# A mixture-of-experts layer: another numbering of the 128 slots of a unit

## The chip, the cores and the metric

The kernel runs on one core of a Trainium2 chip. The metric is the device time of one execution in microseconds (us), less is better. The engines are TensorE (PE; its weight loads are PEld), VectorE (DVE), ScalarE (ACT), GpSimd (POOL) and SyncE (SP). Sixteen DMA engines serve the transfers that SP and POOL issue.

## The reference, cut to what matters

One layer works on 384 tokens of width 1024. It is a token mixer (attention and a recurrent scan) and after it a mixture of experts, on which the change works:

```python
scores = jax.nn.sigmoid((x2 @ p['router_w']).astype(f32))
biased = scores + p['router_b'].astype(f32)
...  # 4 of 8 groups of experts, then
_, eidx = lax.top_k(jnp.where(emask > 0, biased, -jnp.inf), TOP_K)      # TOP_K = 6 of 64
wsel = wsel / jnp.sum(wsel, axis=-1, keepdims=True) * ROUTED_SCALE
...
def expert(acc, e):
    wg, wu, wd, ge = e
    y = (jax.nn.silu(x2 @ wg) * (x2 @ wu)) @ wd
    return acc + ge[:, None] * y, None
```

So there are 384 x 6 = 2304 pairs of a token and an expert, 36 for an expert on average. An expert has 2 MiB of weights for its first product (w13) and 1 MiB for its second (wd), 64 experts 192 MiB.

## The kernel before, in words

**Stages.** Up to about 520 us the kernel does the modulation, the mixer and its output. Then DVE computes the routing while PE does the shared expert. After it PE works through 38 units of expert work, and at the end the six rows of each token are read back, summed, normalised and written out.

**Units.** A unit is one pass over 128 rows (the 128 partitions). 12 units hold one expert each: experts 0 to 3, whose lists are made by a matmul early (the static units), and the 8 of the other experts that have most tokens. 26 units hold two experts, one in rows 0 to 63 and one in rows 64 to 127. The experts beyond the first four are ranked by their number of tokens, and unit by unit three paired units and one single one follow each other, 7 experts in four units. On this input the reference's own routing gives these counts (of the single units, and of paired ones as first + second): 23, 71, 23, 28, then 53+31, 47+31, 47+30, 92, 47+30, 47+28, 46+27, 74, 46+27, 46+26, 45+26, 61, 45+26, 44+25, 44+24, 59, 44+24, 43+22, 42+21, 59, 41+21, 40+20, 38+19, 56, 38+19, 37+16, 36+16, 55, 34+15, 34+14, 34+11, 55, 34+10, 33+4. Units are numbered from 0 in this order.

**Slots.** A token's place among the tokens of its expert (`pos`, counted from 0 in PSUM bank 7) is its row in the unit. DVE turns it into an address in a list in HBM (`slot_lists`, one entry of 16 bytes for each of 128 x 38 slots): `pmain = pos * 38 + base`. `base` is the unit's column, and for the second expert of a pair 64 rows more. What exceeds a unit's room is sent to other addresses (`pover`). The result is picked for each of a token's six choices (`sel`, `oht`, `dest`), cast to integers (`desti`), and POOL writes the 18 groups of 128 entries with indirect DMAs (L634), reads all lists back in one DMA (L639, `lists`) and goes on to gathers. A list is filled from its first slot on, so a unit's used rows are contiguous from row 0, and from row 64.

**Gather and scatter.** For unit n POOL issues a gather of rows of `h2_scratch` (4096 bytes each) into one of four buffers `xg` (L615), three units ahead, and after the unit a scatter of its rows to `expert_rows` (L622). Slots without a token have an index out of bounds, and no row is moved for them. So the rows moved are 2304 in each direction. The three first gathers take the static lists; the one of unit 3 stands in POOL's queue behind the 18 writes of lists and the read of L639, and PE needs it in `tokens_t(3)`.

**Weights.** SP loads w13 (L471) and wd (L477) of each expert into five slots. A load waits for the step that used the slot last (`gu_ps`, `dn_ps`). These waits and the order of SP's queue set how far loads run ahead. PE's order in a step is: first product of unit n (`up_step`), transposes of the tokens of unit n+1, second product of unit n-1 (`down_step`), transposes of unit n.

**The table of constants.** `c_route` holds `row + 1` in its first 128 columns (`iota1`). For the static units DVE compares it with `pos + 1` and so makes the matrices that put a token into its row (L1329).

Of the kernel before, what the change touches and what calls it, by code (L numbers as in the profile page):

```python
# [8 lines left out]
I32 = mybir.dt.int32  # L9
U32 = mybir.dt.uint32  # L10
ALU = mybir.AluOpType
# [3 lines left out]
P = 128  # L15
D = 1024
KC = D // P
TT = 3
# [9 lines left out]
E_N = 64  # L28
# [10 lines left out]
N_UNIT = N_SINGLE + N_PAIR  # L39
# [128 lines left out]
def rep(ap, n):  # L168

    return ap.unsqueeze(1).to_broadcast([ap.shape[0], n, ap.shape[1]])  # L170
# [7 lines left out]
def program(nc, A, O):  # L178
    ctx = ExitStack()
    with ctx:  # L180
# [5 lines left out]
        def sem(name):  # L186
            if name not in names:
                names[name] = ctx.enter_context(nc.semaphore(name))
            return names[name]
# [12 lines left out]
        def cst(n):  # L202
            o, w = OFF_C[n]
            return const[:, o:o + w]
# [8 lines left out]
        def sm(at, n=1):  # L213
            return small[:, at:at + n]
# [103 lines left out]
        def te(at):  # L318
            return ar(at, 192).rearrange("p (t e) -> p t e", t=TT)

        oht = ar(39600, 384).rearrange("p (k e) -> p k e", k=TOP_K)
        pover, csum, scores, biased = te(39984), te(40176), te(40368), te(40560)
# [19 lines left out]
        rec = sm(492, 72).bitcast(I32).rearrange("p (k w) -> p k w", w=4)  # L342
# [6 lines left out]
        def rk(at, n, parts=P):  # L349
            return early[0:parts, 3072 + at:3072 + at + n]  # L350
# [3 lines left out]
        base, cap, rcol, place = rk(196, E_N), rk(260, E_N), rk(324, 1, E_N), rk(326, E_N, E_N)  # L354
        expert_at = rk(390, E_N, 1).bitcast(I32)
        pmain, pdif = (a.rearrange("p (t e) -> p t e", t=TT) for a in (rk(456, 192), rk(648, 192)))
# [4 lines left out]
        def cc(at, n=1):  # L361
            return col[:, at:at + n]
# [4 lines left out]
        def unit_list(m):  # L367
            return slist[:, m, :] if m < N_STATIC else lists[:, UNITS[m][0], :]

        win = A["w_in"].rearrange("(p c) n -> p c n", c=KC)  # L370
        w_chunk = [ar(chunk_at[i], KC * P * n).rearrange("p (c n) -> p c n", c=KC)
                   for i, (_, n) in enumerate(CHUNKS)]

        def by(eng, out, in0, in1):
# [580 lines left out]
        def _(dve):  # L955
            n_own = [0]

            def own(ins):

                n_own[0] += 1  # L960
                ins.then_inc(sem("dve_own"), 1)
                dve.wait_ge(sem("dve_own"), n_own[0])
# [37 lines left out]
            for s in range(2):  # L1000
                dve.tensor_copy(mcol[:, 0, s, :].rearrange("p (h k) -> p h k", h=2), mt[:, s, 0])
                ins = dve.scalar_tensor_tensor(out=Acol[:, s, :].rearrange("p (h k) -> p h k", h=2), in0=mt[:, s, 1],
                                               scalar=1.0, in1=g4, op0=ALU.add, op1=ALU.mult)
# [52 lines left out]
            for j in range(9):  # L1056
                dve.wait_ge(sem("hb_ps"), j + 1)
                b = ps[:, 2 + j % 6, 0:T]
                if j < 5:
                    ins = dve.scalar_tensor_tensor(out=raw[:, j, :], in0=raw[:, j, :],  # L1060
                                                   scalar=cc(C_QG if j < 4 else C_KG), in1=b,
                                                   op0=ALU.mult, op1=ALU.mult)
                else:
                    ins = dve.scalar_tensor_tensor(out=kkb[:, j - 5, :], in0=zs[:, j - 1, :],
                                                   scalar=cc(C_KK + j - 5), in1=b, op0=ALU.mult, op1=ALU.mult)
# [68 lines left out]
            for p in range(3):  # L1134
# [64 lines left out]
                if p < 2:  # L1199
                    for d in range(2):  # L1200
# [8 lines left out]
                        for j in range(4):  # L1209
                            k = 3 * (4 * d + j) + blk  # L1210
                            ins = dve.scalar_tensor_tensor(out=Sp[d][:, j, :], in0=src[:, j, :],
                                                           scalar=scE[:, k:k + 1], in1=cst("blk"),
                                                           op0=ALU.mult, op1=ALU.mult)
# [19 lines left out]
            for t in range(TT):  # L1233
# [7 lines left out]
                                              scalar=ry[:, t:t + 1], in1=MB[:, 0, s, :], op0=ALU.mult,  # L1241
                                              op1=ALU.mult), "y_ev")
# [4 lines left out]
                                             in1=MB[:, 1, s, :], op0=ALU.mult, op1=ALU.mult))  # L1247
# [55 lines left out]
            for t in range(TT):  # L1303
# [19 lines left out]
            pos = ps[:, 7, 0:TT * E_N].rearrange("p (t e) -> p t e", t=TT)  # L1323
            dve.wait_ge(sem("pos_ps"), 1)
            own(dve.scalar_tensor_tensor(out=p1, in0=pos[:, :, 0:N_STATIC], scalar=1.0, in1=emask[:, :, 0:N_STATIC],
                                         op0=ALU.add, op1=ALU.mult))
            for s in range(N_STATIC):
                for t in range(TT):
# [11 lines left out]
                                         op0=ALU.mult, op1=ALU.add))  # L1340
            own(dve.scalar_tensor_tensor(out=keyc, in0=ps[0:E_N, 0, 256:257], scalar=64.0,
                                         in1=ranks_c[0:E_N, 64:65], op0=ALU.mult, op1=ALU.add))
# [12 lines left out]
            tokens_t(0)  # L1355

            own(dve.tensor_tensor(pdif, pos, rep(cap, TT), ALU.subtract))
            own(dve.scalar_tensor_tensor(out=pmain, in0=pos, scalar=float(N_UNIT), in1=rep(base, TT),
                                         op0=ALU.mult, op1=ALU.add))
            own(dve.scalar_tensor_tensor(out=pover, in0=pdif, scalar=float(E_N), in1=rep(iota, TT),  # L1360
                                         op0=ALU.mult, op1=ALU.add))
            own(dve.tensor_scalar(pdif, pdif, -0.5, None, ALU.is_gt))
            own(dve.scalar_tensor_tensor(out=pover, in0=pover, scalar=float(OVER), in1=pmain,
                                         op0=ALU.add, op1=ALU.subtract))
# [619 lines left out]
def host_layout(inputs):  # L1984
# [24 lines left out]
    def by_column(v):  # L2009
# [23 lines left out]
    rec = np.zeros((P, TT, TOP_K, 4), np.int32)  # L2033
    token = np.arange(T, dtype=np.int32).reshape(TT, P).T
    rec[..., 0] = token[:, :, None] * TOP_K + np.arange(TOP_K, dtype=np.int32)
    rec[..., 1] = token[:, :, None]
    row = np.arange(P, dtype=np.float32)
    tile = np.arange(TT, dtype=np.float32)
    choice = np.arange(TOP_K, dtype=np.float32)
    a["c_route"] = np.concatenate([  # L2040
        np.tile(row + 1, (P, 1)), np.tile(row[:E_N], (P, 1)), rec.reshape(P, -1).view(np.float32),
        np.tile((TOP_K * tile[:, None] + choice + 1).reshape(1, -1), (P, 1)),
        (TOP_K * (P * tile[None, :] + row[:, None]) - TOP_K * tile - 1)], 1).astype(np.float32)
    vals = np.zeros((P, TT, N_STATIC, 4), np.float32)
# [33 lines left out]
```

## Time and profile before

| | us |
|---|---|
| median of 3 runs | 1185.87 |
| lowest and highest of them | 1174.51, 1187.16 |
| the profiled execution, its own time | 1189.08 |
| its span | 1187.2 |

| engine | busy us | share of the span |
|---|---|---|
| PE | 970.4 | 82% |
| DVE | 386.8 | 33% |
| ACT | 221.4 | 19% |
| POOL | 167.8 | 14% |
| DMA queue of SP | | 56.9% of 16 engines |
| DMA queue of POOL | | 4.4% of 16 engines |

The mean granted clock of TensorE is 0.895. The span is the profiled execution without 1.9 us around it. The shares are means over stages with different limits, and the stage of the units, from about 597 us to 1141 us, has its own.

### The profile page before, as it was taken

To read this page: it belongs to the slowest core of one execution; us is meant where nothing else is said; L and a number is where in the kernel's file an instruction comes from. 1 tells how busy PE (TensorE), PEld (TensorE's weight loads), DVE (VectorE), ACT (ScalarE), POOL (GpSimd) and SP (SyncE) were. 2 spreads that over 40 slices of the span, in tenths; PEclk is the share of its full clock that TensorE was granted. 3 is DMA by queue.
4 is the path that set the end of the run, shared out by engine and by line. 5 is a ranking of instruction groups with operands and counts; after the bars stand their busy time and mean duration, and the time that the engine had idled before them with its cause. 6 is when DMAs were issued, how large, how long until landed. Compare 5 with 4: busy or idle time off the path is not lost. (4 is left out here: it accounts for less than half of the span.)

```text
span 1187.2 us, 16692 instructions
## 1 busy us (share of the span) xinstructions
PE 970.4 (82%) x6687; PEld 524.9 (44%) x6687; DVE 386.8 (33%) x783; ACT 221.4 (19%) x445; POOL 167.8 (14%) x172
## 2 busy tenths in 40 slices
PE   5799998456999999999969979696978887878820
PEld 1455453134898888455433434242323333333300
DVE  0332396785454544455211101010111111101137
ACT  2212411323314131230101111010111111111101
POOL 0000000820105000001611111111101011111000
PEclk9899997769999868998989989898989988989875
DMA  9972610000032201742679999999999999999545
GB/s 374 397 293 87 233 36 1 5 0 1 4 114 81 75 3 49 289 158 107 238 274 367 422 425 423 419 419 390 416 373 413 380 381 389 394 397 374 197 186 233
DMA packets 48462, 291.32 MB, mean 245 GB/s; under 512 B 13504, under 2 KB 14160, under 8 KB 27760
## 3 DMA queue, kind: packets, MB, share of 16 engines
q1 hardware_dynamic: 36528, 270.72, 56.9%
q0 software_dynamic: 11856, 19.52, 4.4%
q8 instruction: 54, 0.88, 0.3%
q14 instruction: 24, 0.20, 0.0%
HBM read 287.64 MB, written 24.00 MB: 263 GB/s over the span
## 5 line engine op out<-in xcount | busy, mean ns | idle before, releaser
L1430 PE MATMUL ps<-arena 64*64 64x32 f32 (+9 forms) x5568 | 782.7, 385 | 98.7 <-DMA arena<-in_w 74.3
L1430 PEld LDWEIGHTS ps<-arena 64*64 64x64 f32 (+3 forms) x5568 | 392.8, 165 | 432.3 <-issue 353.7
L1255 DVE TENSOR_TENSOR arena<-arena,ps 128x256 f32<-128x256 f32 x41 | 17.3, 421 | 365.6 <-ACT arena L887 365.6
L1433 PE MATMUL ps<-const,arena 128*128 128x128 f32 x553 | 100.8, 317 | 42.0 <-DVE arena L1106 28.9
L1433 PEld LDWEIGHTS ps<-const,arena 128*128 128x128 f32 x553 | 75.4, 181 | 99.8 <-issue 75.3
L887 ACT ACTIVATE arena<-ps 128x256 f32<-128x256 f32 x41 | 15.7, 384 | 351.8 <-PE ps L1430 351.8
L622 POOL DMA_INDIRECT expert_rows<-modrow,arena x19 | 19.0, 1002 | 228.2 <-DVE modrow L1273 228.2
L622 POOL DMA_INDIRECT expert_rows<-arena x19 | 19.1, 1007 | 226.8 <-DVE arena L1273 207.9
L1022 DVE SCALAR_TENSOR_TENSOR arena<-ps,col,arena 128x127 f32<-128x127 f32 (+1 forms) x60 | 25.0, 416 | 61.6 <-ACT arena L717 60.0
L1430 PE MATMUL ps<-arena,small 128*32 128x512 f32 x192 | 29.4, 696 | 14.6 <-DMA arena<-in_w_ada 14.6
L576 POOL TENSOR_TENSOR arena<-arena,const 128x512 f32<-128x512 f32 x12 | 15.0, 1274 | 126.1 <-ACT arena L798 126.1
L1273 DVE TENSOR_SCALAR modrow<-ps,arena 128x512 f32<-128x512 f32 x19 | 14.3, 751 | 56.3 <-PE ps L1430 56.3
L1273 DVE TENSOR_SCALAR arena<-ps,arena 128x512 f32<-128x512 f32 x19 | 14.3, 751 | 55.9 <-PE ps L1430 55.9
L1262 DVE COPY arena<-ps 128x512 f32<-128x512 f32 x38 | 26.3, 692 | 18.8 <-PE ps L1433 18.3
L549 POOL DMA_DIRECT2D mod_scratch<-modrow x8 | 4.3, 550 | 182.5 <-DVE modrow L984 182.5
L1430 PE MATMUL ps<-arena,early 64*128 64x384 f32 (+3 forms) x64 | 26.1, 550 | 4.7 <-DVE arena L1077 2.4
L893 ACT ACTIVATE arena<-ps 128x512 f32<-128x512 f32 x38 | 22.7, 598 | 36.1 <-PE ps L1433 36.1
L804 ACT ACTIVATE arena<-ps 128x512 f32<-128x512 f32 x36 | 21.3, 596 | 35.1 <-PE ps L1433 35.1
L1405 DVE TENSOR_TENSOR arena<-arena 128x1024 f32<-128x1024 f32 x18 | 22.1, 1225 | 15.7 <-DMA arena<-expert_rows 15.2
L1433 PEld LDWEIGHTS ps<-const,adarow 128*128 128x128 f32 x160 | 20.0, 191 | 12.7 <-issue 12.1
L376 POOL TENSOR_TENSOR arena<-arena 128x384 f32<-128x384 f32 x24 | 25.0, 1077 | 0.1
L615 POOL DMA_INDIRECT adarow<-h_scratch,arena x20 | 20.5, 1026 | 28.2 <-DVE arena L1336 19.3
(224 smaller groups left out, 601.8 us busy)
## 6 DMA issues: line engine op xcount, KB each, us to landing
arena<-in_w SPq DMA_DIRECT2D x64, 2048.0 KB, 28.1
arena<-in_wd SPq DMA_DIRECT2D x64, 1024.0 KB, 28.7
arena<-in_w_ada SPq DMA_DIRECT2D x24, 1024.0 KB, 10.5
arena<-expert_rows SPq DMA_DIRECT2D x6, 1536.0 KB, 17.4
arena<-in_w_in SPq DMA_DIRECT2D x3, 2560.0 KB, 21.8
arena<-mod_scratch SPq DMA_DIRECT2D x8, 512.0 KB, 8.9
arena<-in_w_in SPq DMA_DIRECT2D x1, 3072.0 KB, 25.8
arena<-in_w_out SPq DMA_DIRECT2D x1, 2048.0 KB, 9.6
```

What stands on the lines that cost most here:

```text
L376: return eng.tensor_tensor(out.rearrange("p (b t) -> p b t", b=3), in0.rearrange("p (b t) -> p b t", b=3), in1, ALU.mult)
L615: pool.indirect_dma_start(out=xg[n % 4], out_offset=None, in_=h2_d, in_offset=bass.IndirectOffsetOnAxis(ap=unit_list(n)[:, 1:2], axis=0), ...
L622: pool.indirect_dma_start(out=yk_d, out_offset=bass.IndirectOffsetOnAxis(ap=unit_list(n)[:, 0:1], axis=0), in_=yb[n % 2], in_offset=None, ...
L804: act.activation(Y[d].rearrange("p j h t -> p (j h t)"), ps[:, d, :], ACT.Copy).then_inc(sem("t_ev"), 1)
L893: act.activation(xgT[m % 2][:, 4:8, :].rearrange("p c t -> p (c t)"), ps[:, 1, :], ACT.Copy).then_inc(sem("xta"), 1)
L1022: ins = dve.scalar_tensor_tensor(out=zs[:, j, a:e], in0=b[:, a + off:e + off], scalar=cc(m + j), in1=zs[:, j, a:e], op0=ALU.mult, op1=ALU.add)
L1255: dve.tensor_tensor(hid[n % 2], sgl[n % 2], ps[:, 2 + n % 2, FF:2 * FF], ALU.mult).then_inc(sem("hid"), 1)
L1262: dve.tensor_copy(xgT[m % 2][:, 0:4, :].rearrange("p c t -> p (c t)"), ps[:, 0, :]).then_inc(sem("xtv"), 1)
L1273: dve.tensor_scalar(yb[m % 2][:, 0:512], ps[:, 5, :], unit_list(m)[:, 2:3].bitcast(F32), None, ALU.mult).then_inc(sem("yv"), 1)
L1405: ins = dve.tensor_tensor(ysh[:, t, :], ysh[:, t, :], yk[t][:, k * D:(k + 1) * D], ALU.add)
L1430: return pe.matmul(out, lhsT, rhs, start=start, stop=stop, skip_group_check=True)
L1433: return pe.transpose(out, in_, ident[0:n, 0:n])
```

## The change: rows of a unit in steps of eight

The slot of place `pos` is no longer row `pos`. With a = pos div 8 and b = pos mod 8, for places below 64, it is row a + 8 b: places 0 to 7 lie in rows 0, 8, 16 to 56, places 8 to 15 in rows 1, 9 to 57, and so on. Places 64 to 127 of a single unit follow the same pattern from row 64 on, and the second expert of a pair has its 64 places in rows 64 to 127 in the same pattern. For the static units the constant `iota1` is permuted in the same way, with no instruction. For the others DVE computes 8 pos - 63 a (+ 56 from place 64 on), with a = pos shifted right by 3.

```diff
             own(dve.tensor_tensor(pdif, pos, rep(cap, TT), ALU.subtract))
-            own(dve.scalar_tensor_tensor(out=pmain, in0=pos, scalar=float(N_UNIT), in1=rep(base, TT),
+
+            posi, digit = biased.bitcast(I32), pover
+            own(dve.tensor_copy(posi, pos))
+            own(dve.tensor_scalar(posi, posi, 3, None, ALU.logical_shift_right))
+            own(dve.tensor_copy(digit, posi))
+            own(dve.tensor_scalar(biased, digit, 7.5, 56.0, ALU.is_gt, ALU.mult))
+            own(dve.scalar_tensor_tensor(out=biased, in0=digit, scalar=-63.0, in1=biased, op0=ALU.mult, op1=ALU.add))
+            own(dve.scalar_tensor_tensor(out=pmain, in0=pos, scalar=8.0, in1=biased, op0=ALU.mult, op1=ALU.add))
+            own(dve.scalar_tensor_tensor(out=pmain, in0=pmain, scalar=float(N_UNIT), in1=rep(base, TT),
                                          op0=ALU.mult, op1=ALU.add))
...
     row = np.arange(P, dtype=np.float32)
+
+    place = row.reshape(2, 8, 8).transpose(0, 2, 1).reshape(-1)
...
-        np.tile(row + 1, (P, 1)), np.tile(row[:E_N], (P, 1)), rec.reshape(P, -1).view(np.float32),
+        np.tile(place + 1, (P, 1)), np.tile(row[:E_N], (P, 1)), rec.reshape(P, -1).view(np.float32),
```

DVE's instructions in the routing, from the difference of places and caps to the sum that gives `posx` (`early` holds `pmain` and `pdif`, `arena` the scratch tiles, `ps` is PSUM). Before:

```order
396 L1357 TENSOR_TENSOR early<-ps,early 128x192
397 L1358 SCALAR_TENSOR_TENSOR early<-ps,early 128x192
398 L1360 SCALAR_TENSOR_TENSOR arena<-early,small 128x192
399 L1362 TENSOR_SCALAR early<-early 128x192
400 L1363 SCALAR_TENSOR_TENSOR arena<-arena,early 128x192
401 L1365 TENSOR_TENSOR arena<-arena,early 128x192
402 L1366 TENSOR_TENSOR arena<-early,arena 128x192
```

With the change the same stretch of DVE's queue is:

```order
396 L1357 TENSOR_TENSOR early<-ps,early 128x192
397 L1360 CAST arena<-ps 128x192
398 L1361 TENSOR_SCALAR arena<-arena 128x192
399 L1362 CAST arena<-arena 128x192
400 L1363 TENSOR_SCALAR arena<-arena 128x192
401 L1364 SCALAR_TENSOR_TENSOR arena<-arena 128x192
402 L1365 SCALAR_TENSOR_TENSOR early<-ps,arena 128x192
403 L1366 SCALAR_TENSOR_TENSOR early<-early 128x192
404 L1368 SCALAR_TENSOR_TENSOR arena<-early,small 128x192
```

Six instructions are new (397 to 402), the old L1358 is L1366 now, and all that stands behind it in DVE's queue comes six places later. The queues of PE, ACT, POOL and SP hold the same instructions in the same order.

## Rows read from the trace of the kernel before

**Rows 1.** Who waited for whom, 640 to 1120 us: total, times, longest

```profile
DVE arena L1255 <- ACT arena L887: 317.2, 32, 16.0
ACT arena L887 <- PE ps L1430: 297.1, 32, 15.3
...
PE ps L1430 <- DMA arena<-in_w: 74.3, 20, 6.8
```

**Rows 2.** Stretches: busy us by engine, granted clock, DMA share, GB/s

```profile
600.00:640.00 40.00, 32.52 (x112) 15.47 (x114) 5.17 (x8) 5.45 (x11) 5.76 (x6) 0.87 0.71 271
640.00:800.00 160.00, 142.45 (x601) 57.83 (x598) 20.50 (x33) 21.67 (x45) 23.64 (x24) 0.95 1.01 422
800.00:1080.00 280.00, 227.17 (x917) 94.09 (x918) 33.56 (x54) 34.72 (x72) 36.48 (x36) 0.92 0.97 390
```

**Rows 3.** Timeline of PE, first products of every fourth unit: start, us

```profile
704.51 8.91 PE L1430 MATMUL ps<-arena 128*64 128x512 f32 x32 [6.45 <-DMA arena<-in_w]
...
766.57 8.61 PE L1430 MATMUL ps<-arena 128*64 128x512 f32 x32 [3.66 <-DMA arena<-in_w]
...
811.06 8.55 PE L1430 MATMUL ps<-arena 128*64 128x512 f32 x32 [6.63 <-DMA arena<-in_w]
...
1059.26 9.03 PE L1430 MATMUL ps<-arena 128*64 128x512 f32 x32 [5.90 <-DMA arena<-in_w]
```

**Rows 4.** Stretches in the gather of unit 0

```profile
547.00:547.15 0.15, 0.15 (x2) 0.15 (x1) 0.00 (x0) 0.00 (x0) 0.15 (x1) 0.50 1.32 165
547.15:547.30 0.15, 0.15 (x3) 0.03 (x2) 0.00 (x0) 0.00 (x0) 0.15 (x1) 0.50 0.00 0
547.00:548.40 1.40, 1.40 (x7) 1.27 (x7) 0.60 (x4) 0.07 (x1) 1.10 (x2) 0.50 0.30 68
```

**Rows 5.** Stretches in the scatter of the last unit

```profile
1140.30:1140.90 0.60, 0.00 (x0) 0.00 (x0) 0.00 (x0) 0.00 (x0) 0.00 (x0) 1.00 0.65 246
1140.90:1141.10 0.20, 0.00 (x0) 0.00 (x0) 0.00 (x0) 0.00 (x0) 0.00 (x0) 1.00 0.16 21
```

**Rows 6.** Timeline of DVE in the routing

```profile
555.62 0.35 DVE L1357 TENSOR_TENSOR early<-ps,early 128x192 f32<-128x192 f32 x1
556.00 0.36 DVE L1358 SCALAR_TENSOR_TENSOR early<-ps,early 128x192 f32<-128x192 f32 x1
556.39 0.36 DVE L1360 SCALAR_TENSOR_TENSOR arena<-early,small 128x192 f32<-128x192 f32 x1
556.79 0.26 DVE L1362 TENSOR_SCALAR early<-early 128x192 f32<-128x192 f32 x1
557.08 0.36 DVE L1363 SCALAR_TENSOR_TENSOR arena<-arena,early 128x192 f32<-128x192 f32 x1
```

**Rows 7.** Timeline of POOL from the list writes to the gather of unit 3

```profile
568.12 1.03 POOL L634 DMA_INDIRECT slot_lists<-small,arena  x1 [19.15 <-DVE arena L1380]
...
590.03 0.98 POOL L634 DMA_INDIRECT slot_lists<-small,arena  x1 [0.30 <-issue]
591.01 0.97 POOL L637 MEMSET arena<- 128x1024 f32 x1
596.46 0.60 POOL L639 DMA_DIRECT2D arena<-slot_lists  x1 [4.48 <-DMA slot_lists<-small,arena]
597.37 1.07 POOL L615 DMA_INDIRECT arena<-h_scratch,arena  x1 [0.31 <-issue]
```

**Rows 8.** Timeline of PE where it takes unit 3's tokens, and its last wait for weights

```profile
607.48 1.97 PE L1433 MATMUL ps<-const,arena 128*128 128x128 f32 x8 [10.29 <-DMA arena<-h_scratch,arena]
...
1119.39 13.11 PE L1430 MATMUL ps<-arena 128*64 128x512 f32 x48 [5.13 <-DMA arena<-in_w]
```

**Rows 9.** Chain that ended last, its first pieces

```profile
1138.79 0.98 DMA expert_rows<-modrow,arena
1139.76 1.77 issue
```

## The prediction, as it was made before the run

> **What bounds the kernel now.** I read the waits of the expert stage first. DVE's and ACT's long waits end with PE, and PE's own wait is for first-product weights: 74.3 us in 20 waits [rows 1]. So weights set the pace. The table of stretches shows how. From 640 to 800 us all 16 DMA engines are busy (share 1.01) and move 422 GB/s; from 800 to 1080 us it is 390 GB/s at a share of 0.97 [rows 2], though PE still waits for weights. A transfer is done only when the last of its engines is done, so some engines run dry while another is late. 422 GB/s over 16 engines is 26.4 GB/s for one, or 0.155 us for a row of 4096 bytes, and 0.62 us for the 16 KB that a partition gets of a w13.
>
> How late, the pace tells. From 704.51 to 766.57 us PE starts four units, in 62.06 us. From 811.06 to 1059.26 us it starts sixteen, in 248.2 us or 62.05 for four [rows 3]. Four units take 7 experts, 22.02 MB of weights, 1.376 MB for each DMA engine: 52.1 us at 26.4 GB/s. Every engine serves 8 of the 128 rows. An engine all of whose 8 rows are in use moves 8 rows in and 8 out for each unit, 64 in four units: 0.262 MB, 9.9 us. The sum is 62.0, as measured. If gathers and scatters were spread evenly (252 tokens in 7 experts, so 31.5 rows to an engine), it would be 52.1 + 4.9 = 57.0. The pace is that of an engine with eight used rows in every unit.
>
> **Which rows an engine serves** decides the case. The gather of unit 0 moves 23 rows (68 GB/s for 1.40 us is 23 packets of 4096 bytes) and starts when no other transfer is under way. In its first 0.15 us it starts 165 x 0.15 / 4.096 = 6 packets, in the next 0.15 us none [rows 4]. An engine starts its next packet only after the one before, 0.155 us or more, so six engines hold used rows. With eight rows in a row to an engine, 23 rows would lie on three; dealt singly they would lie on 16. Four consecutive rows to an engine give six. Where an engine's other four rows are, the last scatter shows: it moves 33 + 4 rows, 246 x 0.6 / 4.096 = 36 of them within 0.6 us and the last right behind [rows 5]. Nine engines are needed for that. If the second four were rows 64 to 67, the first engine would have 4 + 4 rows, 1.24 us; so they are 32 rows further, in the same half: rows 0 to 3 and 32 to 35 on the first engine, 8 engines for a half. Engine 0 then has 4 + 1 rows, 0.78 us at most. That fits.
>
> The Trainium skill (DMA: Bandwidth & Descriptors, section The descriptor swizzle) has this for a transfer to 128 partitions: engine = 8 x (p >> 6) + ((p >> 2) & 7). It speaks against a gain here, since steps of eight rows visit only every second engine. The gather and the scatter above agree with it, six and nine engines. By the rule alone the sum of the next part would be the same.
>
> **What the change does to the busiest engine.** Before, a list of n tokens fills rows 0 to n-1, and engine 0 has 8 used rows as soon as n is 36 or more. Now place pos is in row a + 8 b. With a from 0 to 3 the rows of one b are one engine's four consecutive rows; b and b + 4 are 32 rows apart and share an engine. So engines 0, 2, 4 and 6 of the half get the first 32 places, 8 rows each, and only the places from 32 on go to engines 1, 3, 5 and 7. The busiest engine has 8 rows as soon as n is 29 or so. For every unit whose first or only expert has 36 tokens or more nothing is gained: 8 before, 8 after, on four engines in place of one to three (in single units up to eight). The pace of 62.0 us for four units stays. Where n is 28, 34 or 33 it gets worse: 4 to 7 rows in unit 3, 6 to 8 in units 32, 33, 34 and 36, 5 to 8 in unit 37.
>
> **The sum.**
> 1. Six DVE instructions of 192 elements. The starts behind the rows of the same width are 0.39 or 0.40 us apart for a scalar_tensor_tensor, 0.29 for a tensor_scalar [rows 6]. Two of the first kind: 0.79. Two of the second (the shift and the comparison): 0.58. No row shows a cast of this width; it is bounded by the tensor_scalar (0.29) and the scalar_tensor_tensor (0.40). The one that reads PSUM I put at 0.38, as L1357, the other at 0.29. Together 2.04 us, between 1.95 and 2.2. They lie on the path: POOL waits for the end of this routing (L1380) until 568.12, then issues 18 list writes, waits 4.48 us for them, reads the lists, and issues unit 3's gather at 597.37 [rows 7], for which PE waits 10.29 us [rows 8]. Everything behind shifts, the slots for the weights too: in 600 to 640 us the DMA share is 0.71 [rows 2], loads wait for PE there. From 640 on the busiest engine has no gap in which to make it up. +2.0 us. If all were absorbed it would be 0.
> 2. Unit 3's gather has 7 rows on its busiest engine in place of 4, 3 x 0.155 = +0.5 us before PE goes on.
> 3. The busiest engine's extra rows while weights are still coming, that is before PE's last wait at 1119.39 [rows 8]: gathers of units 32 to 34, 36 and 37, 2 x 4 + 3 = 11 rows; scatters of units 32 to 34, 6 rows. 17 x 0.155 = +2.6 us.
> 4. The last scatter, on the chain that ends last [rows 9], has 8 rows on an engine in place of 5: +0.5 us.
> 5. PE, ACT and the sums at the end do the same work on permuted rows, and the static lists differ by a constant table alone, without an instruction: 0, with no cover needed.
>
> 5.6 us in all. The profiled execution would take 1189.1 + 5.6 = 1194.7 us. It lies 0.27% above the median, so for the median I take 1185.87 + 5.6 = 1191.5 us. With term 1 at 0 and term 3 at its gathers alone it is 1188.6; with the dearest casts and one 16 KB packet of queueing (0.62 us) at start and end, 1193.
>
> **The rivals.**
> *The change spreads the rows (faster).* If an engine served eight consecutive rows, row a + 8 b would be on engine b, and n places would put n/8, rounded up, on the busiest where 8 lay before. Over the gathers of units 7 to 37 that is 189 in place of 248, over the scatters of units 4 to 34 191 in place of 248: 116 x 0.155 = 18.0 us less, and with +2.0 for DVE and about -1 for term 4 and the start, -17: 1169 us. For it speaks that the pace of 62.0 fits it just as well, since it too has eight rows on the first engine. Against it speak six packets at once of 23 rows [rows 4] and 36 rows in 0.6 us, which five or six engines would need 1.24 us for [rows 5]. Both are short stretches of one transfer, so it keeps a chance. A mixture (scatters by eights, gathers by fours) would give half of it, 1182 us.
>
> *Four late engines are later than one (slower).* A load is done with the last of its 16 shares. Now four engines have a full queue at the end of the stage, where engine 0 alone had. They do not finish together: each is up to one 16 KB packet off. If each of PE's 20 waits for weights [rows 1] became 0.6 us longer, it would be +12 us on top, 1203.5 us. It decides once the four do not carry the same backlog over from load to load. Against it: an engine with a queue loses nothing by being late once, and the pace was 62.06 with three engines full (lists of 44 to 47) and 62.05 in the mean of the stretch where lists fall to 36 and two of them drop out [rows 3].
>
> *Rows dealt singly (slower).* With row i on engine i mod 16 contiguous rows are spread best, and a step of eight puts a pair's rows, 4 + 4, on few engines where 3 + 2 lay: 3 rows more each way in 26 paired units, 26 x 6 x 0.155 = +24 us, 1212 us with the rest. Six engines of 16 [rows 4] and the pace of 62.0, not 57, speak against it.
>
> **How the numbers follow.** The first case has 0.74, the spread 0.10, the mixture 0.04, the four late engines 0.09, the single rows 0.03. The three runs of before lie between 1174.5 and 1187.2, so about 1% is what a measurement can tell from no change. Faster by over 1% (below 1174) holds the spread and 0.01 of the rest, 0.11. Slower by over 1% (above 1197.7) holds the two slow rivals and 0.01 of the first case, 0.13. Within 1%: 0.76. The range must leave out no more than 0.2: from 1180, which takes in the mixture at 1182 and leaves out the spread, to 1204, which takes in the four late engines.
>
> **What the profile would show.** Right, if DVE's stretch grows by about 2.0 us and unit 3's gather starts at about 599.4; if the step of four units stays at 62 us; if the GB/s from 800 to 1080 us stay near 390; if PE waits for weights about 74 us in about 20 waits, and its last such wait ends near 1124. The gather of unit 0 should then start four packets at once, not six. Wrong, if the step of four units falls to 59 or 60 us (the spread) or rises (the others), or if unit 0's gather starts more than six at once.

## The result, and the profile after

The changed kernel takes 1196.28 us in the median of 20 runs (1183.6 to 1201.26), the kernel before 1187.96 us in 20 runs beside them (1174.51 to 1191.2). The ratio is 1.0056 with an interval of [1.003, 1.0081]: 3.6 to 9.6 us slower, 6.7 us in the middle. The medians lie 8.3 us apart. A ratio and its interval leave out executions more than 1.5% above the fastest of their kernel, a median keeps them. The profiled execution after took 1200.99 us with a span of 1199.2, where 1189.08 and 1187.2 stood before; its 12.0 us of difference are taken apart here.

PE's waits in the expert stage (changed kernel: total, times, longest; the first three rows from 640 to 1120 us) answer to [rows 1]. The last two rows take the same work as [rows 1] do, 644.8 to 1132 us, since here the stage begins 4.8 us later and its last first product starts at 1131.03:

```profile
DVE arena L1255 <- ACT arena L887: 312.0, 31, 16.9
ACT arena L887 <- PE ps L1438: 292.5, 31, 16.3
...
PE ps L1438 <- DMA arena<-in_w: 71.1, 20, 7.6
...
PE ps L1438 <- DMA arena<-in_w: 75.6, 21, 7.6
PE ps L1438 <- DMA arena<-in_wd: 4.5, 4, 1.9
```

Weights still set the pace. The window of [rows 1] ends here before the last first product, and alone would make the waits look 3 us shorter; over the same work PE waits 80.1 us for weights of both kinds, where it was 74.3 and 1.4 before, together 75.7. So these waits are 4.4 us longer than before. The stretches (busy us by engine, granted clock, DMA share, GB/s) answer to [rows 2], and the last two, in the gather of unit 0, to [rows 4]:

```profile
640.00:800.00 160.00, 142.55 (x585) 57.78 (x585) 21.39 (x35) 22.41 (x47) 23.24 (x23) 0.95 1.00 416
800.00:1080.00 280.00, 227.74 (x917) 94.43 (x914) 31.68 (x51) 33.36 (x69) 35.36 (x35) 0.91 0.95 385
549.75:549.90 0.15, 0.15 (x2) 0.15 (x1) 0.00 (x0) 0.00 (x0) 0.15 (x1) 0.50 0.74 111
549.90:550.05 0.15, 0.15 (x2) 0.03 (x1) 0.00 (x0) 0.00 (x0) 0.15 (x1) 0.50 0.71 82
```

The first 0.15 us of unit 0's gather move 111 x 0.15 / 4.096 = 4 packets, and the next 3: four engines work, where six had started at once. From 640 us on the GB/s fall by 6 and by 5: a little more time for the same bytes, spread over the whole stage.

DVE in the routing (timeline: start, us, engine, line, operation) answers to [rows 6]:

```profile
558.02 0.35 DVE L1357 TENSOR_TENSOR early<-ps,early 128x192 f32<-128x192 f32 x1
558.41 0.36 DVE L1360 CAST arena<-ps 128x192 int32<-128x192 f32 x1
558.80 0.26 DVE L1361 TENSOR_SCALAR arena<-arena 128x192 int32<-128x192 int32 x1
559.09 0.26 DVE L1362 CAST arena<-arena 128x192 f32<-128x192 int32 x1
559.39 0.26 DVE L1363 TENSOR_SCALAR arena<-arena 128x192 f32<-128x192 f32 x1
559.68 0.36 DVE L1364 SCALAR_TENSOR_TENSOR arena<-arena 128x192 f32<-128x192 f32 x1
560.08 0.36 DVE L1365 SCALAR_TENSOR_TENSOR early<-ps,arena 128x192 f32<-128x192 f32 x1
560.47 0.36 DVE L1366 SCALAR_TENSOR_TENSOR early<-early 128x192 f32<-128x192 f32 x1
```

From the first cast to the instruction that was there before, 558.41 to 560.47, it is 2.06 us. But L1357 itself starts at 558.02, where it started at 555.62 in [rows 6]. These 2.4 us arose before any changed instruction had run. They are a difference between two executions, and no part of the change.

POOL's list writes and unit 3's gather, for [rows 7]:

```profile
572.58 1.02 POOL L634 DMA_INDIRECT slot_lists<-small,arena  x1 [20.86 <-DVE arena L1388]
...
601.78 1.06 POOL L615 DMA_INDIRECT arena<-h_scratch,arena  x1 [0.31 <-issue]
```

They are 4.5 and 4.4 us later: the 2.4 and the 2.06. PE's rows for [rows 3, 8] are unit 3's tokens, two first products five steps of four units apart, the tokens of the last unit, and the last first product that waits for weights:

```profile
612.28 1.97 PE L1441 MATMUL ps<-const,arena 128*128 128x128 f32 x8 [10.63 <-DMA arena<-h_scratch,arena]
...
755.74 9.91 PE L1438 MATMUL ps<-arena 128*64 128x512 f32 x32 [5.86 <-DMA arena<-in_w]
...
1069.72 9.94 PE L1438 MATMUL ps<-arena 128*64 128x512 f32 x32 [7.12 <-DMA arena<-in_w]
...
1121.69 1.16 PE L1441 MATMUL ps<-const,adarow 128*128 128x128 f32 x8
...
1131.03 13.43 PE L1438 MATMUL ps<-arena 128*64 128x512 f32 x48 [4.52 <-DMA arena<-in_w]
```

The row of the kernel before for the tokens of the last unit is this one:

```profile
1109.44 1.16 PE L1433 MATMUL ps<-const,adarow 128*128 128x128 f32 x8
```

With it the span falls into three parts. Up to unit 3's tokens: 607.48 before [rows 8], 612.28 after, +4.8. From there to the last unit's tokens, which I call the stage: 1109.44 - 607.48 = 502.0 before, 1121.69 - 612.28 = 509.4 after, +7.4. From there to the end: 77.8 before, 77.5 after, -0.3. The sum is 11.9. The chain that ended last answers to [rows 9]:

```profile
1150.74 0.97 DMA expert_rows<-modrow,arena
1151.72 2.26 issue
```

The second piece has grown from 1.77 to 2.26 us. That is the last scatter's +0.5.

So the start did what was forecast and the stage did not: 7.4 us, where the forecast has the 17 rows of its term 3, 2.6 us. The step of four units is (1069.72 - 755.74) / 5 = 62.8 us, from unit 13 to unit 33. Before, unit 13's first product starts at 748.87 and unit 33's at 1059.26 [rows 3], which makes it 62.1 between the same units:

```profile
748.87 8.92 PE L1430 MATMUL ps<-arena 128*64 128x512 f32 x32 [6.79 <-DMA arena<-in_w]
```

### The profile page after: what moved, and what is told of

It is laid out like the page before. It is cut to its first block and busy times, and to the rows that moved or that the text cites. A ratio compares the mean times of both kernels' runs of the same rounds, so it can differ in the third digit from the quotient of the medians.

```text
span 1199.2 us, 16698 instructions
## 1 busy us (share of the span) xinstructions
PE 973.9 (81%) x6687; PEld 527.1 (44%) x6687; DVE 387.8 (32%) x789; ACT 221.5 (18%) x445; POOL 166.9 (14%) x172
## 5 line engine op out<-in xcount | busy, mean ns | idle before, releaser
L1438 PE MATMUL ps<-arena 64*64 64x32 f32 (+9 forms) x5568 | 787.4, 387 | 103.0 <-DMA arena<-in_w 75.6
L904 ACT ACTIVATE arena<-ps,arena 128x512 f32<-128x512 f32 x19 | 13.1, 688 | 61.6 <-PE ps L1438 61.6
```

Source lines behind the costliest of these rows:

```text
L1438: return pe.matmul(out, lhsT, rhs, start=start, stop=stop, skip_group_check=True)
```

## Experiments

The first four ran on one chip, beside the kernel before at 1188.72 us. All pairs swapped, the half gathers, and X = 20 and 28 ran on a second chip beside 1188.17 us; X = 0, 8, 16 and 24 on a third beside 1186.85 us. In all of them the stage of the profiled execution is the firmer number: three executions with the rows numbered as before (the kernel before, the next experiment, and the one with X = 0 further down) give 502.0, 502.7 and 500.6 us, while whole executions of one kernel differ by up to 20 us.

**The six instructions alone.** All six stay and take their time, but return the place unchanged, and the rows keep their order:

```diff
-            own(dve.tensor_scalar(biased, digit, 7.5, 56.0, ALU.is_gt, ALU.mult))
-            own(dve.scalar_tensor_tensor(out=biased, in0=digit, scalar=-63.0, in1=biased, op0=ALU.mult, op1=ALU.add))
-            own(dve.scalar_tensor_tensor(out=pmain, in0=pos, scalar=8.0, in1=biased, op0=ALU.mult, op1=ALU.add))
+            own(dve.tensor_scalar(biased, digit, 7.5, 0.0, ALU.is_gt, ALU.mult))
+            own(dve.scalar_tensor_tensor(out=biased, in0=digit, scalar=0.0, in1=biased, op0=ALU.mult, op1=ALU.add))
+            own(dve.scalar_tensor_tensor(out=pmain, in0=pos, scalar=1.0, in1=biased, op0=ALU.mult, op1=ALU.add))
-    place = row.reshape(2, 8, 8).transpose(0, 2, 1).reshape(-1)
+    place = row
```

> The six DVE instructions stay and the numbering is the old one (the factors are 0, 0 and 1, and the constant is in its old order). The routing is 2.04 us longer and every unit's busiest DMA engine has its old rows. The theory of four consecutive rows to an engine expects +2.0 us against the kernel before (1.0017), and unit 3's gather 2 us later after the end of the shared part. If the slots for weights absorb the delay, 0. The theory that four late engines cost more than one expects the same +2, so that the change as it was measured (+8 us of medians, ratio 1.0056) has 4 to 6 us left for the numbering.

**The changed kernel once more**, beside it on the same chip:

> The changed kernel once more, on the chip of the three others. Four consecutive rows: +5.6 us against before, so 3.6 us over the run with the DVE instructions alone (17 rows of 0.155 us on the busiest engine before PE's last wait, 0.5 us at unit 3, 0.5 us at the last scatter). Four late engines are later than one: 6 us or more over the run with the DVE instructions alone, and a step of four units of 62.6 us or more in the stretch where both kernels have 8 rows on the busiest engine, as in the first trace of the changed kernel.

The six instructions alone took 1190.12 us (ratio 0.9998 [0.9971, 1.0025]), the changed kernel 1198.19 us (1.0084 [1.0056, 1.0112]). The two intervals don't overlap: the numbering costs 8.1 us between these medians and 10 us by the ratios, and the 2 us of the instructions are below what the first interval can tell. PE's timelines, with the instructions alone and then with the whole change, show where (tokens of unit 3, of unit 33, of the last unit):

```profile
611.66 1.97 PE L1441 MATMUL ps<-const,arena 128*128 128x128 f32 x8 [11.23 <-DMA arena<-h_scratch,arena]
...
1052.80 1.16 PE L1441 MATMUL ps<-const,adarow 128*128 128x128 f32 x8
...
1114.36 1.15 PE L1441 MATMUL ps<-const,adarow 128*128 128x128 f32 x8
```

```profile
610.98 1.97 PE L1441 MATMUL ps<-const,arena 128*128 128x128 f32 x8 [10.67 <-DMA arena<-h_scratch,arena]
...
1055.14 1.16 PE L1441 MATMUL ps<-const,adarow 128*128 128x128 f32 x8
...
1120.58 1.16 PE L1441 MATMUL ps<-const,adarow 128*128 128x128 f32 x8
```

The stage is 502.7 us with the instructions alone and 509.6 with the whole change, +6.9. Of these, 3.0 lie before unit 33's tokens (444.2 against 441.1) and 3.9 in the four units behind them (65.4 against 61.6). Of the forecast's 17 rows at most the 11 of the gathers can fall into the first part, 1.7 us, which leaves 0.9 for the second. Both parts are larger than that. The step of four units from unit 13 to unit 33 is 62.7 us with the whole change ((1066.70 - 753.38) / 5) and 62.1 with the instructions alone ((1063.73 - 753.11) / 5). So the marks set for the rival of the four late engines, 6 us or more and a step of 62.6 or more, were met, and the forecast's 3.6 us was not. The runs with X, further down, ask whether it is the number of full engines or which ones they are.

**A step of four rows.** If an engine serves rows 0 to 3 and 32 to 35 of a half, places spread evenly when place pos goes to row 4 (pos mod 8) + (pos / 8 mod 4) + 32 (pos / 32), in whole numbers. This is one instruction more than the change has:

```diff
-            own(dve.tensor_scalar(biased, digit, 7.5, 56.0, ALU.is_gt, ALU.mult))
-            own(dve.scalar_tensor_tensor(out=biased, in0=digit, scalar=-63.0, in1=biased, op0=ALU.mult, op1=ALU.add))
-            own(dve.scalar_tensor_tensor(out=pmain, in0=pos, scalar=8.0, in1=biased, op0=ALU.mult, op1=ALU.add))
-            own(dve.scalar_tensor_tensor(out=pmain, in0=pmain, scalar=float(N_UNIT), in1=rep(base, TT),
+            own(dve.tensor_scalar(posi, posi, 2, None, ALU.logical_shift_right))
+            own(dve.tensor_copy(posx, posi))
+            own(dve.scalar_tensor_tensor(out=digit, in0=digit, scalar=-7.75, in1=pos, op0=ALU.mult, op1=ALU.add))
+            own(dve.scalar_tensor_tensor(out=pmain, in0=posx, scalar=7.0, in1=digit, op0=ALU.mult, op1=ALU.add))
+            own(dve.scalar_tensor_tensor(out=pmain, in0=pmain, scalar=4.0 * N_UNIT, in1=rep(base, TT),
```

> Steps of four rows in place of eight: place pos goes to row 4 b + (a mod 4) + 32 (a div 4) of its half, a = pos div 8, b = pos mod 8, so that eight places in a row visit all eight engines if an engine serves four consecutive rows and the four 32 rows further. One DVE instruction more than in the change. Four consecutive rows: the busiest engine falls from 237 rows to 189 in the gathers of units 7 to 37 and from 242 to 191 in the scatters of units 4 to 34, 99 x 0.155 = 15.3 us less, +2.3 us for DVE, so -13 us against before (0.989), and the step of four units falls to 59 or 60 us. Eight consecutive rows to an engine: step four puts each pair of places on one engine, 4 engines get the first 8 places twice over, the busiest has 7 or 8 rows as before, and the time is +2.3 us.

It took 1175.14 us, ratio 0.99 [0.9876, 0.9924]: 12 us less than before by the ratio, where the step of eight beside it had 10 us more. A timeline of PE (unit 3's tokens, two first products four steps of four units apart, the last unit's tokens):

```profile
605.86 1.97 PE L1442 MATMUL ps<-const,arena 128*128 128x128 f32 x8 [10.62 <-DMA arena<-h_scratch,arena]
...
762.74 10.06 PE L1439 MATMUL ps<-arena 128*64 128x512 f32 x32 [4.17 <-DMA arena<-in_w]
...
1001.87 9.96 PE L1439 MATMUL ps<-arena 128*64 128x512 f32 x32 [3.94 <-DMA arena<-in_w]
...
1094.05 1.16 PE L1442 MATMUL ps<-const,adarow 128*128 128x128 f32 x8
```

The stage is 488.2 us and the step of four units (1001.87 - 762.74) / 4 = 59.8. In the stretch from 800 to 1080 us the rate is 403 GB/s, where the kernel before has 390:

```profile
800.00:1080.00 280.00, 239.09 (x965) 97.34 (x964) 34.30 (x55) 35.96 (x74) 38.39 (x38) 0.93 0.99 403
```

The two numberings do the same work and differ in the engines that they visit. The spread that a step of eight did not bring came with a step of four. That is what the Trainium skill has for a transfer to 128 partitions (DMA: Bandwidth & Descriptors, section The descriptor swizzle); the traces agree for the gathers and scatters too, with -13.8 us of stage for the one step and +7.4 for the other.

**A step of four, and the halves swapped.** A pair's larger list lies in rows 0 to 63 and its smaller one in rows 64 to 127, so that the first eight engines keep more rows. Here the second half of the pairs has its lists the other way round:

```diff
-                plan.append((N_SINGLE + pair, N_SINGLE + N_PAIR + pair))
+                first, second = N_SINGLE + pair, N_SINGLE + N_PAIR + pair
+                plan.append((second, first) if pair >= N_PAIR // 2 else (first, second))
...
```

The arithmetic of `base` follows it; it is left out here.

> As the steps of four, and in the 13 later paired units the expert with more tokens takes rows 64 to 127. Four small DVE instructions more, in a stretch where DVE waits for PE 4.5 us. Four consecutive rows, and the busiest engine sets the pace: the busiest has 152 rows in the gathers of units 7 to 37 and 161 in the scatters of units 4 to 34, 166 fewer than before, 25.7 us less, +2.3 us for DVE: -23 us (0.980), and the step of four units near 58 us in the later half. If the mean load of the 16 engines or PE sets the pace there (57 us and about 55 us for four units), it is not much below the steps of four: -15 to -18 us.

It took 1158.37 us, ratio 0.9714 [0.9673, 0.9754]: 34 us less than before by the ratio and 30 by the medians, where 23 were expected. PE's timeline:

```profile
608.00 1.97 PE L1446 MATMUL ps<-const,arena 128*128 128x128 f32 x8 [7.02 <-DMA arena<-h_scratch,arena]
...
1087.52 1.16 PE L1446 MATMUL ps<-const,adarow 128*128 128x128 f32 x8
```

The stage is 479.5 us, 22.5 less than before. From the last unit's tokens to the end of the span (1157.3) it is 69.8 us in place of 77.8, and nearly all of the difference is at the last first product:

```profile
1092.63 10.52 PE L1443 MATMUL ps<-arena 128*64 128x512 f32 x48 [0.29 <-DMA arena<-in_w]
```

Its wait was 5.13 us before, and it then took 13.11 us [rows 8] in place of 10.52: 4.8 and 2.6 us, 7.4 of the 8.0. The expectation had priced the stage alone, and left out that the last wait goes too, and with it the slower product behind it.

**All pairs swapped.** The same, with every pair's smaller list in rows 0 to 63 (on another chip than the run before it):

> Steps of four rows, and in all 26 paired units the expert with more tokens takes rows 64 to 127, since the 12 single units fill rows 0 to 63 first. The busiest engine then has 277 rows in the gathers of units 7 to 37 and the scatters of units 4 to 34 together, 36 fewer than with 13 units swapped and 202 fewer than before. If the busiest engine still sets the pace: 5.6 us below the run with 13 units swapped, about -38 us against before (0.968), and the stretch from the transposes of unit 3's tokens to those of unit 37's near 474 us (479.5 there, 502.0 before). If the mean of the engines or PE sets the pace by now: within 2 us of that run.

It took 1158.47 us, ratio 0.9732 [0.9698, 0.9767]: no gain over the version with half the pairs swapped, where 5.6 us were expected. PE's timeline and the stretch from 800 to 1060 us:

```profile
610.50 1.97 PE L1445 MATMUL ps<-const,arena 128*128 128x128 f32 x8 [8.30 <-DMA arena<-h_scratch,arena]
...
1081.42 1.16 PE L1445 MATMUL ps<-const,adarow 128*128 128x128 f32 x8
```

```profile
800.00:1060.00 260.00, 226.84 (x945) 94.53 (x945) 33.56 (x54) 35.00 (x72) 36.48 (x36) 0.95 1.01 423
```

The stage is 470.9 us, 31 less than before, and now the DMA share is 1.01 at 423 GB/s to 1060 us. The first products of units 13 and 33 start at 747.80 and 1034.63 us, so four units take 57.4 us, where the prediction's sum for an even spread is 57.0. So there the sum of the bytes is the bound, and another numbering has next to nothing left to give.

What it gained in the stage over the version with half the pairs swapped, 8.6 us, it gave back outside: 5.6 us behind the stage (75.4 us to the end in place of 69.8), and 2.5 in front, which is no more than two executions differ there. The 5.6 us are again at the last first product:

```profile
1090.27 12.22 PE L1442 MATMUL ps<-arena 128*64 128x512 f32 x48 [4.04 <-DMA arena<-in_w]
```

It waits 4.04 us in place of 0.29 and takes 12.22 us in place of 10.52, 5.5 us together. The stretches of this product, with half the pairs swapped and then with all, give the granted clock, 1.00 and 0.86:

```profile
1092.60:1103.00 10.40, 10.37 (x48) 4.01 (x48) 0.73 (x2) 0.90 (x3) 0.99 (x1) 1.00 0.26 107
...
1090.30:1102.50 12.20, 12.20 (x49) 4.54 (x49) 0.42 (x1) 0.39 (x1) 0.00 (x0) 0.86 0.23 92
```

Why the last weights came later against PE than with half the pairs swapped was not tried.

**Half the bytes of each gather.** To tell whether the busiest engine's load is one of bytes, the kernel before with 2048 bytes for each row in its gathers (the scatters stay whole):

```diff
-                pool.indirect_dma_start(out=xg[n % 4], out_offset=None, in_=h2_d,
+                pool.indirect_dma_start(out=xg[n % 4][:, 0:D // 2], out_offset=None, in_=h2_d.rearrange("t (h n) -> (t h) n", h=2),
```

> The kernel before, with gathers that move 2048 bytes for each used row, not 4096 (the other half of a token's row is left out, so that the expert outputs are those of other data). As many packets, the same rows, the same engines. If bytes on the busiest engine set the pace: 237 rows x 0.0775 us = -18.4 us. If it is the number of packets and the turns between POOL's and SP's queue: 0. If only the mean of the engines counts: 144 rows less, -9 to -11 us at most.

It took 1166.15 us, ratio 0.9806 [0.9783, 0.9828], 22 us less. PE's timeline gives a stage of 480.6 us, 21.4 less, beside 18.4 expected from half of 8 rows in each gather on the busiest engine:

```profile
619.00 1.97 PE L1433 MATMUL ps<-const,arena 128*128 128x128 f32 x8 [9.38 <-DMA arena<-h_scratch,arena]
...
1099.64 1.16 PE L1433 MATMUL ps<-const,adarow 128*128 128x128 f32 x8
```

The mean of the engines would have given 9 to 11 us, so the load that counts is that of the busiest engine. Whether it is one of bytes or of packets this run does not tell, for the packets are not as many as before. The queue of POOL, before and then here (packets, MB, share of 16 engines):

```profile
q0 software_dynamic: 11856, 19.52, 4.4%
...
q0 software_dynamic: 9424, 14.80, 3.4%
```

There are 2432 packets less. Half rows were moved two in a packet: of POOL's packets with 4096 bytes the trace has 4608 before, one for each row in and out, and 3441 here, where the whole rows of the scatters alone are 2304.

**Which of the eight engines is full.** The kernel before fills the first engine of each half first. With place pos in row pos xor X (X = 0, 8, 16, 24) the places go first to the first, third, fifth or seventh engine; the step of eight fills these four together. Three instructions are added each time, `place_at` stands for `pos` in `pmain`, and the constant is permuted in the same way. Shown for X = 16:

```diff
+            posi, place_at = biased.bitcast(I32), pover
+            own(dve.tensor_copy(posi, pos))
+            own(dve.tensor_scalar(posi, posi, 16, None, ALU.bitwise_xor))
+            own(dve.tensor_copy(place_at, posi))
...
```

X = 0:

> The numbering of before, row = pos, with three DVE instructions (cast, exclusive or with 0, cast; about 0.98 us). With four consecutive rows to an engine the first DMA engine of a half has 8 rows in nearly every unit. +1.0 us against before. It is the control of the three others. All four theories on the extra cost of the change (8 us between the run with its DVE instructions alone and the changed kernel, where 3.6 were forecast) expect the same here.

X = 8:

> row = pos xor 8: the same rows in number on every engine, but the fullest one is the third of a half, with the same three DVE instructions. If DMA engines differ in pace (so that the slowest of the four full ones sets the pace of the change), one of the runs with the third, fifth and seventh engine full is 3 to 6 us above the control. If it is the number of full engines that costs (a load waits for the last of four), all three equal the control within the interval.

X = 16:

> row = pos xor 16: the fullest engine is the fifth. Engines differ in pace: 3 to 6 us above the control, here or in one of its two neighbours of this call. The number of full engines costs: equal to the control.

X = 24:

> row = pos xor 24: the fullest engine is the seventh. Engines differ in pace: 3 to 6 us above the control, here or in one of its two neighbours of this call. The number of full engines costs: equal to the control.

Then two more with one execution each, X = 20 and X = 28, for the sixth and the eighth engine, on another chip:

> row = pos xor 20: the fullest engine is the sixth of a half. The stretch from the transposes of unit 3's tokens to those of unit 37's took 500.6 to 502.7 us with the first or third engine fullest and 507.4 and 505.8 us with the fifth and seventh. If the engines of the second four are slower as a group, 505 us or more here; if only those two are, 500 to 503 us.

> row = pos xor 28: the fullest engine is the eighth of a half. As with the sixth: 505 us or more if the second four are slower as a group, 500 to 503 us if only the fifth and seventh are.

PE's timelines for X = 0, and then for X = 16 (tokens of unit 3 and of the last unit), show how the stage is read:

```profile
593.47 1.97 PE L1438 MATMUL ps<-const,arena 128*128 128x128 f32 x8 [10.18 <-DMA arena<-h_scratch,arena]
...
1094.08 1.16 PE L1438 MATMUL ps<-const,adarow 128*128 128x128 f32 x8
```

```profile
610.86 1.97 PE L1438 MATMUL ps<-const,arena 128*128 128x128 f32 x8 [10.21 <-DMA arena<-h_scratch,arena]
...
1118.26 1.16 PE L1438 MATMUL ps<-const,adarow 128*128 128x128 f32 x8
```

For X = 16 the first products of units 13 and 33 are these, (1067.31 - 752.94) / 5 = 62.9 us for four units:

```profile
752.94 7.46 PE L1435 MATMUL ps<-arena 128*64 128x512 f32 x22 [6.29 <-DMA arena<-in_w]
...
1067.31 3.68 PE L1435 MATMUL ps<-arena 128*64 128x512 f32 x8 [5.13 <-DMA arena<-in_w]
```

All six, the stage and the step worked out in the same way:

| engine filled first | stage, us | step of four units, us | median, us | ratio to before |
|---|---|---|---|---|
| first (X = 0) | 500.6 | 61.9 | 1188.5 | 1.0023 [0.9979, 1.0068] |
| third (X = 8) | 502.4 | 62.1 | 1187.32 | 1.0001 [0.9957, 1.0045] |
| fifth (X = 16) | 507.4 | 62.9 | 1191.76 | 1.0073 [1.0036, 1.0109] |
| sixth (X = 20) | 503.1 | 62.2 | 1177.91, one run | |
| seventh (X = 24) | 505.8 | 62.5 | 1192.35 | 1.007 [1.0024, 1.0116] |
| eighth (X = 28) | 501.2 | 61.8 | 1189.02, one run | |

With the fifth or the seventh engine fullest the same rows take 3 to 7 us longer than with any of the others in the trace. The intervals of these two lie above 1 and those of the first and third hold it, though they overlap. These four ran on one chip, 12 executions each: the median of the 24 with the fifth or seventh is 1192.35 us, that of the 24 with the first or third 1188.0. So on this chip it matters which engine is full. The sixth and the eighth ran on another chip with none of the four beside them, so that they do not differ from the first and third there is one trace each, and no comparison.

The step of eight fills the fifth and the seventh too. If the slowest of the four full engines sets the pace, the stage should be 507.4 plus the 15 extra rows before the last unit's tokens, 15 x 0.155 = 2.3, which is 509.7, beside the 509.4 and 509.6 measured, and the step 62.9, beside 62.8 and 62.7. Each case is one profiled execution and the sum is made after the fact, so it is an account that fits, and it is not shown by a run of its own. A run with several engines full but neither the fifth nor the seventh among them would tell it from a cost of the number of full engines; there is none.

## Why the prediction was right, and its size

It gave 1191.5 us within 1180 to 1204 and most of its chance to no change. The median measured is 1196.28. Against the kernel before beside it, 5.6 us were forecast, and 6.7 (by the ratio) or 8.3 (by the medians) measured; in the repeat on one chip it was 10 and 9.5. That 5.6 and 6.7 lie so close is in part luck: the terms of the sum are 4 to 5 us too low, and the interval of the ratio alone is 6 us wide.

**What bounds the kernel** was right. PE waits for first-product weights 75.6 us over the same work as before; half the bytes in the gathers took 21.4 us off the stage, and three better spreads 13.8, 22.5 and 31.

**Four consecutive rows and four rows 32 further** was right. Unit 0's gather starts four packets at once, not six, and a step of four gave what a step of eight could not. The rivals that made a gain, or a loss of 24 us, of the step of eight are refuted: the step of four units rose by 0.7 us, and did not fall by 2 or 3.

**Term 1**, the six instructions, was 2.04 us and measured 2.06. The two casts took 0.36 us (the one that reads PSUM) and 0.26, with the price of a scalar_tensor_tensor and a tensor_scalar. **Term 2**, unit 3's gather, is inside the 4.8 us of the start, of which 2.4 are from before the change and 2.06 are term 1: 0.3 is left for it, beside 0.5. **Term 4**, the last scatter, was 0.5 and measured 0.49. Neither the 2 us nor the 0.3 can be seen in whole executions: the six instructions alone gave 0.9998 [0.9971, 1.0025]. Unit 3's gather came at 601.78 in place of 599.4, which is the 2.4 us of the other execution.

**Term 3** was mis-sized. "The pace of 62.0 us for four units stays", and 17 rows add 2.6 us: the stage grew by 7.4 us in one comparison and by 6.9 in the other. From unit 13's first product to unit 33's it grew by 3.6 and 2.7 us, and at most the 6 extra rows of the gathers of units 32 to 34, 0.9 us, can play a part in that; the rest arose where the busiest engine has 8 rows in both numberings. PE's waits for weights, over the same work, grew by 4.4 us (75.7 to 80.1). PE's last wait, forecast to end near 1124, ended at 1131.03, of which 2.4 us are those of the other execution. The sum took all engines at one price, 0.155 us for a row, and a full engine as no worse for having three others beside it. At least one of these two is wrong here. The full engine was the first, and the step of eight brought in the fifth and the seventh, with which the stage was about 1% longer in the runs with one engine full: that covers the 4 to 5 us, but it is argued from those runs. The rival of the four late engines had this direction at a chance of 0.09, and its marks, a step of 62.6 or more and 6 us or more, were met; its size was not: 0.6 us at each of 20 waits made 12 us, and the waits grew by 4.4. Whether the number of full engines costs something by itself was not tried apart from which engines they are.

With terms 1, 2 and 4 as measured (2.06, 0.3, 0.5) and 7 for the stage the forecast would have been some 10 us, 1196 us; the ratio puts it at 6.7 and the medians at 8.3. The tail gives some back: apart from the last scatter it is 0.8 us shorter in the profile after.

## What to carry to other kernels

Before rows are renumbered to spread a transfer, read from a partly filled gather how many packets start at once, and from it which rows share an engine; a step that is right for another grouping costs its instructions and gives nothing. Where a transfer's last share releases the bound engine, add up the load of the busiest DMA engine, of whatever transfers fill it, and not the mean: the DMA share looked full at 0.97 while 31 us of the stage were to be had from the halves and the step. Here the share was 1.01 to 1060 us when the step of four units had come down to 57.4 us, the even spread's 57.0; past that, only fewer bytes would help, which was not tried. And look at the first wait behind the stage: half of the pairs swapped and all of them took the same time in the end, since one gained in the stage what the other gained at the last first product. Two windows of waits can be compared only if they hold the same work.

## What was not expected of the hardware

**It matters which DMA engine is full.** With the same rows and bytes on one engine of a half, the stage took 500.6 to 503.1 us with the first, third, sixth or eighth full and 505.8 and 507.4 us with the seventh and the fifth, one trace each, the sixth and the eighth on another chip. The medians of whole executions say the same of the first, third, fifth and seventh. Why is not known, and whether it is the same engines on other chips is open too.

**Half rows went two in a packet.** A gather of 2048 bytes for each row did not keep its count of packets: POOL's queue had 9424 and not 11856.

**A wait before a product cost a second time.** The last first product took 10.52 us behind a wait of 0.29 us, at a granted clock of 1.00, and 12.22 us behind one of 4.04, at 0.86. In the kernel before it took 13.11 us behind 5.13 [rows 8], at 0.80.

**Most of the spread between executions is made far from the change.** Here is the stretch from 400 to 500 us, ahead of the routing, in the profiled execution of the kernel before and then with X = 0:

```profile
400.00:500.00 100.00, 95.35 (x1284) 73.83 (x1284) 46.33 (x96) 22.83 (x44) 5.00 (x4) 0.81 0.31 117
```

```profile
400.00:500.00 100.00, 93.37 (x1308) 66.04 (x1307) 53.97 (x103) 26.05 (x52) 5.00 (x4) 0.98 0.34 128
```

The granted clock is 0.81 in one and 0.98 in the other, that is at 2.4 GHz nearly throughout, where the first spends a part at the lower level of 1.2 GHz; PE was busy 95% and 93% of the stretch. The second reaches unit 3's tokens at 593.47 us and the first at 607.48, 14 us apart, though the second has three instructions more. A stage of one's own, measured between two rows of the same trace, told a difference of 5 us that single executions would have buried.
